# A two-layer hybrid trunk on 8 cores: transposes moved from TensorE to DMAs, and the first transfers reordered

**Profiler page.** The page is one execution under the profiler, slowest core; times in us unless marked ns, Lnnn a source line. Parts: engine busy times, 40 slices in busy tenths (PEclk is TensorE's granted clock), DMA queues, the critical chain, the costliest instruction groups (busy, mean ns, idle before and its releaser), DMA issues.

```text
span 1847.7 us, 28041 instructions; the slowest of 8 cores (1842.7 to 1847.7 us)
## 1 busy us (share of the span) xinstructions
PE 1780.4 (96%) x9180; PEld 848.8 (46%) x9180; DVE 911.1 (49%) x1611; ACT 518.1 (28%) x954; POOL 631.1 (34%) x816
## 2 busy tenths in 40 slices
PE   4897999999999999999999999999999999999998
PEld 2443455544444444454444444444544444444443
DVE  3554555535343343276666666666762513314228
ACT  3356777310111101132222223223441010010113
POOL 4313455510000000057667666667871000000002
PEclk9898999999999999999999999999999999999999
DMA  8611002242122213112014014112122212121004
GB/s 228 113 28 35 1 13 35 46 75 46 31 44 41 49 37 57 29 18 41 1 24 75 6 19 75 24 15 55 35 44 49 46 29 40 35 46 23 1 1 183
DMA packets 23757, 82.99 MB, mean 45 GB/s; under 512 B 2880, under 2 KB 3136, under 8 KB 23616
## 3 DMA queue, kind: packets, MB, share of 16 engines
q0 software_dynamic: 16704, 60.82, 19.0%
q1 hardware_dynamic: 6624, 20.26, 3.5%
q10 hardware_dynamic: 288, 0.10, 0.0%
HBM read 133.60 MB, written 8.39 MB: 77 GB/s over the span
## 4 chain that ended last, share of the span: by engine, by line
PE 91%; DVE 3%; issue 2%; ACT 2%; DMA 1%; POOL 1%; ACTq 0%; POOLq 0%; DVEq 0%; SPq 0%
PE pm L557 84%; PE pm L562 2%; PE pm L739 1%; PE pm L734 1%; DMA h<-x 1%; DVE h L903 1%; PE pm L730 1%; POOL xn L1185 0%; DVE arena L1144 0%; DMA wring<-wtiles 0%; PE pm L721 0%; DVE hnT L934 0%; ACT arena L855 0%; ACT arena L836 0%; POOL nst L1163 0%
## 5 line engine op out<-in xcount | busy, mean ns | idle before, releaser
L557 PE MATMUL pm<-hnT,wring 128*128 128x512 bf16 x3968 | 884.0, 382 | 6.3 <-DVE hnT L934 5.2
L557 PEld LDWEIGHTS pm<-hnT,wring 128*128 128x128 bf16 x3968 | 389.6, 99 | 476.5 <-issue 22.2
L557 PE MATMUL pm<-wring,arena 128*128 128x512 bf16 x2176 | 495.8, 379 | 12.4 <-ACT arena L855 10.6
L903 DVE TENSOR_TENSOR h<-pm,h 128x512 f32<-128x512 f32 x416 | 286.8, 690 | 237.2 <-PE pm L557 234.9
L1039 DVE TENSOR_TENSOR arena<-pm,arena 128x512 bf16<-128x512 f32 x176 | 121.7, 692 | 458.7 <-PE pm L557 458.7
L557 PEld LDWEIGHTS pm<-wring,arena 128*128 128x128 bf16 x2176 | 211.5, 98 | 265.3 <-issue 14.6
L862 ACT ACTIVATE arena<-pm 128x512 f32<-128x512 f32 x176 | 105.1, 597 | 726.9 <-PE pm L557 726.9
L1154 POOL DMA_DIRECT2D wring<-wtiles x116 | 64.8, 562 | 699.1 <-PE pm L557 661.6
L557 PE MATMUL pm<-wring,hnT 128*128 128x512 bf16 x1280 | 299.8, 379 | 0.0
L557 PEld LDWEIGHTS pm<-wring,hnT 128*128 128x128 bf16 x1280 | 122.1, 98 | 133.3
L874 ACT ACTIVATE arena<-pm 128x512 bf16<-128x512 f32 x64 | 38.2, 597 | 284.4 <-PE pm L557 284.4
(11 more groups left out here) (111 smaller groups left out, 1267.6 us busy)
## 6 DMA issues: line engine op xcount, KB each, us to landing
wring<-wtiles POOLq DMA_DIRECT2D x116, 512.0 KB, 7.2
h<-x SPq DMA_DIRECT2D x16, 512.0 KB, 13.7
out<-arena SPq DMA_DIRECT2D x16, 512.0 KB, 2.7
xn<-positions SPq DMA_DIRECT2D x4, 256.0 KB, 4.7
arena<-ret_norm_w SPq DMA_DIRECT2D x4, 256.0 KB, 5.6
arena<-norm_final_w SPq DMA_DIRECT2D x1, 512.0 KB, 5.9
smask<-c_smask SPq DMA_DIRECT2D x1, 256.0 KB, 20.4
arena<-hgrn_norm_w SPq DMA_DIRECT2D x1, 256.0 KB, 20.6
```

The costliest lines, as they stand in the source:

```text
L557: mm = eng.matmul(out, lhsT=lhs[i], rhs=rhs[i], start=i == 0, stop=i == n - 1)
L903: bk.release(eng.tensor_tensor(out=hs, in0=bk.of(*use)[:, :], in1=hs, op=ALU.add), *use)
```

**Starting point.**

| what | value |
|---|---|
| time, median of 3 runs | 1848.05 us (1846.9 to 1848.34) |
| the profiled execution | 1849.38 us |
| span of its slowest core | 1847.7 us (1842.7 to 1847.7 over the cores) |
| mean granted TensorE clock, by core | 0.988 to 0.992 |
| transfers, share of 16 engines' span | software queue 19.0%, hardware queue 3.5% |

**Task.**

```python
D_MODEL, BATCH, SEQ, FFN_HIDDEN, EPS = 1024, 8, 2048, 2816, 1e-6

def rmsnorm(x, w):
    xf = x.astype(jnp.float32)
    return (xf * lax.rsqrt(jnp.mean(xf * xf, axis=-1, keepdims=True) + EPS) * w).astype(x.dtype)

def hgrn2_mixer(q, f, i, g, lb, norm_w):          # 4 heads, 128x128 state, chunks of 64
...
    new_state = exp(b_last) * state + einsum('bhck,bhkv->bhkv', k * exp(b_last - b), v)
    o = o_inter + o_intra                         # then RMSNorm per head, times silu(g)
...
def retention_mixer(q, k, v, g, pos, norm_w):     # 4 heads, key 256, value 512, chunks of 128
    qh = rotary(q, pos)
    kh = rotary(k, pos) * (256 ** -0.5)
    scores = jnp.einsum('bnihd,bnjhd->bnhij', qc, kc) * d_mat
    o_intra = jnp.einsum('bnhij,bnjhv->bnihv', scores, vc)
    new_state = chunk_decay * state + jnp.einsum('bchk,bchv->bhkv', k_dec, vn)
    o = o_intra + o_inter
    y = (o - mean(o)) * lax.rsqrt(var(o) + EPS) * norm_w * jax.nn.silu(g)

def reference(...):
    h = x
    for layer in range(2):
        hn = rmsnorm(h, norm_mix_w[layer])
        if layer == 0:
            a, b, c, q, f, i, g = split(hn @ even_w_in)
            mix = concatenate([short_conv_mixer(a, b, c, conv_w), hgrn2_mixer(q, f, i, g, lb, hgrn_norm_w)]) @ even_w_out
        else:
            q, k, v, g = split(hn @ odd_w_in)
            mix = retention_mixer(q, k, v, g, positions, ret_norm_w) @ odd_w_out
        h = h + mix
        hn = rmsnorm(h, norm_ffn_w[layer])
        gate, up = jnp.split(hn @ ffn_w_in[layer], 2, axis=-1)
        h = h + (jax.nn.silu(gate) * up) @ ffn_w_out[layer]
    return rmsnorm(h, norm_final_w)
```

**Modification.** All transposes but those of the first norm and of the recurrence's k become `dma_start_transpose` from SyncE: the normed tiles of the other three norms straight into `hnT` (VectorE then multiplies them by the norm's weight in place), the recurrence's output into `mixt`, retention's k into `ki_sb` (VectorE scales it in place) and retention's output into `yT`. So that one DMA reads a tile of k in one piece, GpSimd writes `kT` by tile (c, a, s). Retention's output projection comes three tiles behind, with a third `yT`. The banks that the transposes took go to the projections' rotations. SyncE now walks the list of steps too, and issues its other transfers between. At the start the first weight tile waits for nothing, the next two for x's first and second tile, and x's tiles from the fifth on wait for the third one, not for the first weight tile; the other nine ring tiles are asked for after the last tile of the first norm is scaled.

```diff
@@ -213,8 +213,8 @@
     def norm_step():
         for s in np0.step():
             yield s
-            if s[0] == "scale" and s[2] >= 8:
-                yield ("load", 1 if s[2] < T - 1 else 2)
+            if s[0] == "scale" and s[2] == T - 1:
+                yield ("load", 9)
 
     def job(name, j):
         if 0 <= j < NJ:
@@ -314,34 +314,35 @@
     yield ("ffn", 0)
     yield from ffn(0, npf, before_retention, begun=(0,))
     yield ("retention",)
-    for n in range(NT + 2):
+    for n in range(NT + 3):
         if np1.n < T + 3:
             yield from np1.step()
-        if n >= NT - T + 3:
+        if n >= NT - T + 4:
             yield from npg.step()
         if 1 <= n <= NT:
             yield ("ret_mix", n - 1)
+        if n < NT and n % T < T - 1:
+            yield ("k_turn", n)
         if n < NT:
             yield ("ret_v", n)
             yield ("ret_qk", n)
         if n == NT + 1:
             for ci in range(2):
                 yield from gate_up(1, npg, 0, 0, 0, ci, 0, begin=True)
-        if n >= 2:
-            yield ("ret_flip", n - 2)
         if 1 <= n <= NT:
             yield ("ret_norm", n - 1)
+            yield ("ret_turn", n - 1)
         if n < NT:
             yield ("ret_g", n)
             if n % T == T - 1:
                 yield ("used", [(nm, n // T, i) for nm in ("rv", "rg") for i in range(2)])
-        if n >= 2:
-            yield ("ret_out", n - 2, 0)
+        if n >= 3:
+            yield ("ret_out", n - 3, 0)
         yield from rotary(n)
-        if n >= 2:
-            yield ("ret_out", n - 2, 1)
-            if (n - 2) % T == T - 1:
-                yield ("used", [("ro", (n - 2) // T, i) for i in range(2)])
+        if n >= 3:
+            yield ("ret_out", n - 3, 1)
+            if (n - 3) % T == T - 1:
+                yield ("used", [("ro", (n - 3) // T, i) for i in range(2)])
 
     def final(t):
         yield ("final", t)
@@ -468,10 +469,11 @@
     assert AR.off <= 3 * SL
     AR.reset(3 * SL)
     qT = [AR.b(2 * GS).rearrange("p (a s) -> p a s", a=2) for _ in range(3)]
-    kT = [AR.b(2 * GS).rearrange("p (a s) -> p a s", a=2) for _ in range(3)]
+    kT = [AR.b(2 * GS).rearrange("p (c a s) -> p c a s", c=TPG, a=2) for _ in range(3)]
     tt = [AR.f(GS) for _ in range(4)]
     rnw = [AR.f(512), rnw_odd]
     rvec = AR.f(16)
+    yT.append(AR.b(512).rearrange("p (j c) -> p j c", j=4))
 
     AR.reset()
     AR.top = ARENA
@@ -486,6 +488,11 @@
     cpk_in, ident_in, cmask_in, smask_in, gwn_in = (sig(n) for n in ("cpk_in", "ident_in", "cmask_in", "smask_in", "gwn_in"))
     pos_in, rmask_in, rvec_in, fw_in = (sig(n) for n in ("pos_in", "rmask_in", "rvec_in", "fw_in"))
     rnw_in = [sig("rnw_in%d" % i) for i in range(2)]
+    hn_in = [sig("hn_in%d" % i) for i in range(NXN)]
+    yt_in = [sig("yt_in%d" % i) for i in range(3)]
+    mx_in = [sig("mx_in%d" % i) for i in range(2)]
+    ki_in = [sig("ki_in%d" % i) for i in range(2)]
+    hn_ok, ki_ok = sig("hn_ok"), sig("ki_ok")
     out_done = [sig("out_done%d" % i) for i in range(NOT)]
     dve_step, act_step, pool_step = sig("dve_step"), sig("act_step"), sig("pool_step")
     ident_ok, half_ok, mean_sq, xn_ok = sig("ident_ok"), sig("half_ok"), sig("mean_sq"), sig("xn_ok")
@@ -524,20 +531,22 @@
     def xn_ready(p, t):
         return (xn_dve, xn_dve.at(t)) if p == EV and t < TPG else (xn_ok, xn_ok.at(p, t))
 
+    def turned(p, t):
+        if p == EV:
+            return bk.filled("flip", EV, t)
+        return hn_in[t % NXN], hn_in[t % NXN].at(p, t)
+
+    def hn_ready(p, t):
+        if p == EV:
+            return bk.freed("flip", EV, t)
+        return hn_ok, hn_ok.at(p, t)
+
     def unit(u):
         return u // 8, u % 8 // 2, u % 2
 
     def tensor_program(eng):
         pe = Engine(eng)
-        rot = {"pm": 0, "flip": 0, "any": 0, "rec": 0, "ret": 0}
-
-        def bank6():
-            rot["pm"] += 1
-            return (rot["pm"] - 1) % 6
-
-        def bank2():
-            rot["flip"] += 1
-            return 6 + (rot["flip"] - 1) % 2
+        rot = {"any": 0, "rec": 0, "ret": 0}
 
         def bank8():
             rot["any"] += 1
@@ -549,7 +558,7 @@
 
         def bank_ret():
             rot["ret"] += 1
-            return (0, 1, 5)[(rot["ret"] - 1) % 3]
+            return (0, 1, 5, 6)[(rot["ret"] - 1) % 4]
 
         def project(out, lhs, rhs, use):
             n = len(lhs)
@@ -572,16 +581,16 @@
         for s in order:
             if s[0] in ("ffn", "recurrence", "retention"):
                 stage = s[0]
-            elif s[0] == "flip":
+            elif s[0] == "flip" and s[1] == EV:
                 _, p, t = s
-                pt = bk.take(pe, {"even": bank8, "recurrence": bank7, "ffn": bank2, "retention": lambda: 6}[stage](), "flip", p, t)
+                pt = bk.take(pe, bank8(), "flip", p, t)
                 pe.wait_ge(ident_ok, ident_ok.at())
                 pe.wait_ge(*xn_ready(p, t))
                 flip(pt[:, :].bitcast(BF16), xn[t % NXN][:], KD, ("flip", p, t))
             elif s[0] == "conv":
                 u = s[1]
                 cp, g, ci = unit(u)
-                pe.wait_ge(*bk.freed("flip", EV, g * TPG + TPG - 1))
+                pe.wait_ge(*hn_ready(EV, g * TPG + TPG - 1))
                 for nm in "acb":
                     w = w_cols((nm, cp))
                     for v in {0: (0, 1), 1: ()}.get(u, (u,)):
@@ -650,11 +659,6 @@
                         hs_ = slice(hh * 128, (hh + 1) * 128)
                         mm = eng.matmul(pk[:, hs_], lhsT=ktc[t % 2][:, hs_], rhs=V_c[t % 2][:, hs_], start=True, stop=True)
                     bk.fill(mm, "kv", t)
-            elif s[0] == "yflip":
-                t = s[1]
-                pt = bk.take(pe, bank7(), "yflip", t)[:, :].bitcast(BF16)
-                pe.wait_ge(*bk.freed("o", t))
-                flip(pt, y_c[t % 2], 4, ("yflip", t))
             elif s[0] == "mix_out":
                 _, t, half = s
                 p = bk.take(pe, bank7(), "mix_out", t, half)
@@ -662,17 +666,17 @@
                 for i in range(4):
                     pe.wait_ge(*w_at(("eo", i)))
                     w_done[("eo", i)] = ("mix_out", t, half)
-                pe.wait_ge(*bk.freed("yflip", t))
+                pe.wait_ge(mx_in[t % 2], mx_in[t % 2].at(t))
                 project(p[:, :], [mixc[:, j, t * 128:(t + 1) * 128] for j in range(4)] + [mixt[t % 2][:, j, :] for j in range(4)],
                         [w_rows(("eo", j // 2))[:, j % 2, half * 512:(half + 1) * 512] for j in range(8)],
                         ("mix_out", t, half))
             elif s[0] == "gate_up":
                 _, l, gi, c, jp, ci, g, _ = s
                 cs = slice(ci * 128, (ci + 1) * 128)
-                pe.wait_ge(*bk.freed("flip", F0 if l == 0 else F1, g * TPG + TPG - 1))
+                pe.wait_ge(*hn_ready(F0 if l == 0 else F1, g * TPG + TPG - 1))
                 for nm in ("ffg", "ffu"):
                     w = w_cols((nm, l, jp))
-                    p = bk.take(pe, bank6(), nm, l, gi, c, g)
+                    p = bk.take(pe, bank8(), nm, l, gi, c, g)
                     pe.wait_ge(*w_at((nm, l, jp)))
                     project(p[:, 0:GS], [w[:, k, cs] for k in range(KD)], hn_cols(g), (nm, l, gi, c, g))
                     w_done[(nm, l, jp)] = (nm, l, gi, c, g)
@@ -681,7 +685,7 @@
                 grp = ffn_groups()[gi]
                 nk = 2 * len(grp)
                 for half in range(2):
-                    p = bk.take(pe, bank6(), "down", l, gi, t, half)
+                    p = bk.take(pe, bank8(), "down", l, gi, t, half)
                     for j in range(nk):
                         pe.wait_ge(*bk.freed("ffu", l, gi, j, t // TPG))
                     for jp in grp:
@@ -694,8 +698,8 @@
                 _, G_, part = s
                 hh, g = G_ // 4, G_ % 4
                 tag = ("r" + "qk"[part // 2], hh)
-                pe.wait_ge(*bk.freed("flip", RT, g * TPG + TPG - 1))
-                p = bk.take(pe, bank6() if stage == "ffn" else bank_ret(), "rotary", G_, part)
+                pe.wait_ge(*hn_ready(RT, g * TPG + TPG - 1))
+                p = bk.take(pe, bank8() if stage == "ffn" else bank_ret(), "rotary", G_, part)
                 pe.wait_ge(*w_at(tag))
                 w = w_cols(tag)[:, :, (part % 2) * 128:(part % 2 + 1) * 128]
                 project(p[:, 0:GS], [w[:, k, :] for k in range(KD)], hn_cols(g), ("rotary", G_, part))
@@ -705,7 +709,7 @@
                 hh, t = n // T, n % T
                 nm = "rv" if s[0] == "ret_v" else "rg"
                 p = bk.take(pe, bank_ret(), s[0], n)
-                pe.wait_ge(*bk.freed("flip", RT, t))
+                pe.wait_ge(*hn_ready(RT, t))
                 for i in range(2):
                     pe.wait_ge(*w_at((nm, hh, i)))
                     w_done[(nm, hh, i)] = (s[0], n)
@@ -716,10 +720,7 @@
                 q_, k_ = qT[G_ % 3], kT[G_ % 3]
                 ps = bk.take(pe, 7, "ret_qk", n)
```

(141 more changed lines are left out.)

**Effect.** The edit cost 3.5% of the run time.

The kernel became slower: 1912.70 us (median; 1848.19 us for the kernel before), a ratio of 1.0348 with a 95% interval of 1.0333 to 1.0362. The times in this text are medians over all executions, a few of them in a slower state that raises a median by 2 us at most (without these it is 1912.30 here and 1848.05 before), and the ratios leave those out. The span of the slowest core went from 1847.7 to 1911.6 us, and all eight cores are longer (1887.5 to 1911.6 us).

What follows compares the result with a forecast made beforehand. TensorE was taken to bound the kernel; 1848 us less 50 for transposes removed, less 3 for an earlier start, plus 12 for new waits gave 1807 us, range 1785 to 1850, with faster at 0.75.

Steps and rivals of the forecast that it cites:

- 824 transposes away from TensorE: Normed tiles, line 562's second group and line 721: TensorE loses 824 of 952 transposes, 44 to 78.9 us, taken as 50.
- an earlier start: At the start: asking for x earlier, less the first weight tile sharing the transfer engines, saves 3 us net.
- the term for new waits: Waits on k's DMA transposes and where the second layer's first norm keeps pace with the down projection: 12 us added.
- TensorE bounds the kernel, and what leaves its queue comes off the end: Whole kernel: TensorE busy 1780.4 of 1847.7 us, 91% of the chain; removed work shortens it unless new waits arise.
- The prediction's lower bound: TensorE's transposes: 128 columns cost about 53 ns, from matmuls of 128 and 512 columns; 824 of them are 44 us.
- The strongest way to the other side: Retention's k: transposes land late beside weight loads, VectorE stands, 60 tiles lose 1.3 us each, 1873 us; slower given 0.20.

**Why the prediction was wrong.**

Two causes made the kernel slower, and their prices nearly add up. The main one is that a transpose by DMA lands late when weight tiles are loaded beside it: with the weight loads after the first 12 cut to an eighth, and nothing else changed, the kernel took 1855.94 us instead of 1912.70, 57 us less. The second is a ring of waits: the transposes of the last norm, moved to SyncE's queue, went behind the transposes of retention's outputs, and VectorE stood for them before the statistics that the next output depends on. With these 16 tiles turned by TensorE again, and nothing else undone, the kernel took 1871.31 us: 41 us less. With both edits it took 1818.21 us, 94 us less, so that late landing is worth 53 to 57 us and the ring 38 to 41, by which is taken out first. Without either, the change was worth 30 us (1848.4 - 1818.2). The 64.5 us by which the kernel is slower are thus 41 + 53 - 30, to the rounding.

Two limits. The kernel before was not run with its loads cut; TensorE waits for a weight tile neither in its profile nor in that of the changed kernel, so little of the 53 us should be weights that came sooner, but this is argued and not shown. And what exactly delays a transpose between its issue and its landing stays open: the runs show only that it goes with the bytes of the weight loads.

The prediction was 1848 - 50 (824 transposes away from TensorE) - 3 (an earlier start) + 12 (new waits) = 1807 us, 1785 to 1850, and faster: on the wrong side. The step that failed is the term for new waits. Point by point:

- **TensorE bounds the kernel, and what leaves its queue comes off the end.** Right as far as nothing new makes it wait: with neither cause present the kernel was 30 us faster, with 696 of the 824 transposes moved: 43 ns each, net of all else that the change does. The prediction's lower bound, 53 ns each from the difference between a matmul of 128 and one of 512 columns, would make 37 us of them and was near; the 50 us that it took for all 824 was too high. (Its 952 transposes leave out 60 of the recurrence's k, which stay on TensorE, and its last 64 new ones are 48 normed tiles and 16 outputs of the recurrence; neither changes the sum.)
- **Asking for x earlier, net of the first weight tile beside it: 3 us.** Nothing. The waits for the first norm's tiles were 28.8 us (27.3 before), and the recurrence began at the same time to 0.1 us.
- **12 us for new waits.** This is the term that failed, by a factor of eight (94 us). It failed in two ways; the ring is the next point. The first is that the landing time was carried over as a single figure, from 2.7 to 7.2 us, the medians of two kinds of transfer. For an undisturbed transpose that was even too long (2.3 us for k and the outputs, 3.2 us for a norm's tile), but beside a burst of weight loads single ones took 13.9 and 17.2 us, and it is these that the in-order VectorE waits for. With the loads cut to an eighth none took over 5.4 us in the changed order. The Trainium skill says that it does not matter here which queue issues a transfer ("DMA: Bandwidth & Descriptors", section "Issuing engines are not separate DMA queues"): DMAs of SyncE and GpSimd "will ultimately run on the same 16 DMA engines and interleave with each other". The traces agree: with GpSimd's loads cut, the longest landing of SyncE's transposes fell from 17.2 to 5.4 us.
- **The last norm was not in the sum at all.** The prediction looked for trouble with k and where the second layer's *first* norm has to keep pace with the down projection, and gave the last norm's tiles no price. What it did not do was to walk SyncE's new list of steps in order for one tile: output's transpose, norm's transpose, k's transpose, each with its wait, while VectorE's list has the norm's multiplication ahead of the statistics. Read one behind the other they close a ring of 11.2 us (in the trace: statistics to gated output, 1.2 us of SyncE's issue, 3.1 us of landing, multiplication, statistics), and TensorE has some 7 us of work for such a tile (that far apart came the outputs of the kernel before, once the rotary projections had ended). From retention's gated output of tile 53 to that of tile 63 it took 80.8 us before, 131.8 us in the changed kernel, and 79.0 us with the last norm back on TensorE. Some of the 51 us is late landing (8.8 and 17.2 us in place of 3.2); with the loads cut and the ring kept it still took 116.0 us. The clock fell in that stretch too: its mean granted clock was 0.82, and 0.64 in the 25 us around TensorE's wait of 15.2 us, part of it at the lower of TensorE's two levels (1.2 instead of 2.4 GHz); the kernel before had 0.98, and the kernel with the last norm back on TensorE 1.00.
- **The strongest way to the other side**, transposes that land late beside weight loads, so that VectorE stands before it scales k, 1.3 us on each of 60 tiles, 1873 us: this names the main cause, but for k alone and with another price, and it was kept out of the sum. With k turned by TensorE as well as the last norm the kernel took 1853.48 us, 18 us less than with k by DMA. It is not a little on each tile but up to 10 us on the few that meet a weight load, since a head's weights are asked for in bursts of up to four tiles; and the outputs and the other norms' tiles pay as well.

Moving only the statistics ahead of the norm's multiplication did not open the ring. The kernel took 1891.99 us, 21 us less, and VectorE still waited for about every other tile, because the norm's transpose stayed behind the output's in SyncE's queue. With all weights loaded no kernel tried was faster than the kernel before; the nearest, with k and the last norm on TensorE, took 1853.48 us beside 1848.44. An order that issues the norm's transpose ahead of the output's was not tried; nor were loads spread out over a head, which would show how much of the 53 us can be had with all weights loaded.

**What to carry to other kernels.**

When a change moves work to a queue that runs in order, write down for one tile what stands in front of each entry on that queue and on the engines that wait for it, and look for a ring; where its period is longer than the work of the busiest engine (11.2 us against 7 here), the period, not the busy shares, is the price of the tile. Price a transfer by what it takes beside the heaviest traffic that it can meet, not by its median: give those with short slack (k, here) to an engine that does not share the transfer queues, and only those with a tile or two of slack to the DMA engines. And an order edit that shortens a ring's stall without taking the link out leaves part of it, so test by taking the link out.

**What was not expected of the hardware.**

A DMA transpose inside SBUF is fast as a rule: 2.3 us from issue to landing in the median for 128x256 (k) and for 128x512 (retention's output) in bf16 and 3.2 us for 128x1024, of which SyncE is busy with the issue for 1.2 us. Beside weight loads the issue itself stretches, to as much as 8.3 us, so it also holds up what stands behind it on SyncE:

```profile
L1275 SPq DMA_TRANSPOSE hnT<-xn x48: 1231/1242/8257, 210.0 to 1459.8; - x48
...
DMA to landing us min/median/max: 3.0/3.2/17.2
```

(min, median and max of the issue in ns, then of the landing in us, for the norms' tiles.) With the loads cut to an eighth the maxima of the same transposes are 1.9 us and 5.4 us. The transposes also add many small packets: packets under 512 bytes went from 2,880 to 114,368, and the hardware queue's share of the 16 engines from 3.5% to 11.7%, for 27 MB more.
